# The opening of a two-block transformer kernel: order of squares and roots, halves of the first weight block, order of the token parts

## The edit

ScalarE loads one table by hand at the start, and each root stands directly behind its square. The first weight block is loaded by two transfers, each of four of the eight row groups of 128, on two semaphores. It is parted in four quarters (four row groups by 256 columns) in place of four chunks of 128 columns. ScalarE makes the first two token parts, the first quarter, the other four token parts, and then the other quarters; VectorE makes the low parts of all tokens first and then those of the quarters. TensorE waits inside a job for the quarter that the next four row groups need. Near the end of the kernel, one semaphore is folded into another.

```diff
+FIRST = ((0, 0), (4, 0), (0, 2 * P), (4, 2 * P))
 ...
-                sp_q.dma_start(blk(q % W_HELD, [KD, W_COLS]), block_of(w_in, i * W_COLS)).then_inc(S(f"w_in_loaded{q}"), 16)
+                if q == 0:
+                    for half in range(2):
+                        ks = slice(4 * half, 4 * half + 4)
+                        sp_q.dma_start(blk(0, [KD, W_COLS])[:, ks, :], block_of(w_in, i * W_COLS)[:, ks, :])\
+                            .then_inc(S(("w_in_loaded0", "w_in_rest0")[half]), 16)
+                else:
+                    sp_q.dma_start(blk(q % W_HELD, [KD, W_COLS]), block_of(w_in, i * W_COLS)).then_inc(S(f"w_in_loaded{q}"), 16)
 ...
+            nc.scalar.preload_act_table_set("sqrt_and_others")
+            act.wait_ge(S("eps_ready"), 1)
             for t in range(3):
                 n = ROWS[t]
                 src = h[:, t, :] if t < 2 else hM[0:META, :]
                 act.wait_ge(S(f"h_loaded{t}"), 16)
                 link(nc.scalar.activation(nat[0:n, t, :], src, ACT.Square, accum_out=stat[0:n, t:t + 1]))
-            act.wait_ge(S("eps_ready"), 1)
-            for t in range(3):
-                n = ROWS[t]
                 nc.scalar.activation(stat[0:n, 3 + t:4 + t], stat[0:n, t:t + 1], ACT.Sqrt, scale=1.0 / D,
                                      bias=epsc[0:n, :]).then_inc(S("rms_ready"), 1)
 ...
+            def first_high(part):
+
+                k0, c0 = FIRST[part]
+                act.wait_ge(S(("w_in_loaded0", "w_in_rest0")[k0 // 4]), 16)
+                nc.scalar.activation(w_slice(W_HELD, 0, W_COLS, R32)[:, k0:k0 + 4, c0:c0 + 2 * P],
+                                     w_slice(0, 0, W_COLS)[:, k0:k0 + 4, c0:c0 + 2 * P], ACT.Copy)\
+                    .then_inc(S("w_in_high"), 1)
 ...
-            in_high(0)
             for j in range(6):
+                if j == 2:
+                    first_high(0)
                 act.wait_ge(S("hnT_ready"), j + 1)
                 t, k0 = j // 2, 4 * (j % 2)
                 cs = slice(COL0[t], COL0[t] + ROWS[t])
                 nc.scalar.activation(hnTh[:, k0:k0 + 4, cs], hnT[:, k0:k0 + 4, cs], ACT.Copy).then_inc(S("hnT_high"), 1)
+            for part in range(1, 4):
+                first_high(part)
 ...
-            nc.scalar.activation(geluy[:, :, 0:P], geluy[:, :, 0:P], ACT.Gelu_apprx_tanh).then_inc(S("gelu0_made"), 1)
+            nc.scalar.activation(geluy[:, :, 0:P], geluy[:, :, 0:P], ACT.Gelu_apprx_tanh).then_inc(S("evac2_a"), 1)
 ...
-            in_low(0, [0])
+            def first_low(part):
+
+                k0, c0 = FIRST[part]
+                dve.wait_ge(S("w_in_high"), part + 1)
+                nc.vector.tensor_tensor(w_slice(0, 0, W_COLS, R32)[:, k0:k0 + 4, c0:c0 + 2 * P],
+                                        w_slice(0, 0, W_COLS)[:, k0:k0 + 4, c0:c0 + 2 * P],
+                                        w_slice(W_HELD, 0, W_COLS, R32)[:, k0:k0 + 4, c0:c0 + 2 * P],
+                                        ALU.subtract).then_inc(S("w_in_split"), 1)
+
             for j in range(6):
                 dve.wait_ge(S("hnT_high"), j + 1)
 ...
-            in_low(0, range(1, 4))
+            for part in range(4):
+                first_low(part)
 ...
-            dve.wait_ge(S("gelu0_made"), 1)
-            dve.wait_ge(S("evac2_a"), 8)
+            dve.wait_ge(S("evac2_a"), 9)
 ...
-                    pe.wait_ge(S("w_in_split"), 4 * q + (c0 // P + 1 if kind == "T" else 4))
+                    if q:
+                        pe.wait_ge(S("w_in_split"), 4 * q + (c0 // P + 1 if kind == "T" else 4))
 ...
                 for k in range(KD):
+                    if q == 0 and k % 4 == 0:
+
+                        pe.wait_ge(S("w_in_split"), c0 // (2 * P) * 2 + k // 4 + 1)
                     for i, (wh, xh) in enumerate(((True, True), (True, False), (False, True))):
 ...
-            pe.wait_ge(S("evac2_a"), 8)
+            pe.wait_ge(S("evac2_a"), 9)
```

## The computation

```python
def rmsnorm(x, g):
    xf = x.astype(jnp.float32)
    y = xf * lax.rsqrt(jnp.mean(xf * xf, axis=-1, keepdims=True) + EPS)
    return (y * g.astype(jnp.float32)).astype(x.dtype)

def hybrid_mixer(hn, w_in, ...):
    proj = hn @ w_in            # 272 x 1024 times 1024 x 3088
    ...                         # stick-breaking attention, gated linear attention
    return jnp.concatenate([sb_o, gla_o], axis=-1) @ w_out

h = h + hybrid_mixer(rmsnorm(h, norm1_g[l]), w_in[l], ...)
h = h + peer_ffn(rmsnorm(h, norm2_g[l]), ...)     # 128 experts gathered for each token
# then a second block: window attention and a linear recurrence, a dense feed-forward layer
```

## Baseline

| | us |
|---|---|
| runs before, median (lowest to highest) | 1222.47 (1219.06 to 1224.85) |
| profiled execution, its own time | 1221.3 |
| its span in the trace | 1219.6 |
| PE busy | 1044.0 (86%) |
| DVE busy | 692.4 (57%) |
| ACT busy | 542.9 (45%) |
| POOL busy | 503.1 (41%) |
| chain that ended last, by engine | PE 46%, DMA 24%, POOL 11%, ACT 6%, DVE 6%, issue 5% |

### Its profile

One profiled execution on the slowest core, in us unless ns is written; L12 is line 12 of the kernel. 1 busy time (PEld: TensorE's weight loads), 2 busy tenths in 40 slices (PEclk: granted clock), 3 DMA queues, 4 the chain that ended last, 5 costly groups with the idle time before them and its releaser, 6 DMA issues.

```text
span 1219.6 us, 12981 instructions
## 1 busy us (share of the span) xinstructions
PE 1044.0 (86%) x4248; PEld 642.1 (53%) x4248; DVE 692.4 (57%) x1558; ACT 542.9 (45%) x1333; POOL 503.1 (41%) x555
## 2 busy tenths in 40 slices
PE   4989998799988967997667788898986887999996
PEld 4777757344433322552223244443536745998995
DVE  6342224687786655477457766665444654744743
ACT  5333333588554433354246434445332722634542
POOL 1000100777777776777457777776750000000000
PEclk9988798799999998999899999999998987999999
DMA  9421400999999999999999999999985310455420
GB/s 354 173 82 39 168 18 1 349 409 410 408 407 409 409 405 406 409 409 401 403 408 410 409 409 409 409 409 409 406 314 207 138 37 34 150 195 207 175 102 34
DMA packets 106430, 345.77 MB, mean 284 GB/s; under 512 B 10128, under 2 KB 10144, under 8 KB 106240
## 3 DMA queue, kind: packets, MB, share of 16 engines
q0 software_dynamic: 73856, 268.73, 55.5%
q1 hardware_dynamic: 32512, 76.27, 17.1%
HBM read 343.92 MB, written 1.05 MB: 283 GB/s over the span
## 4 chain that ended last, share of the span: by engine, by line
PE 46%; DMA 24%; POOL 11%; ACT 6%; DVE 6%; issue 5%; SPq 0%; DVEq 0%; POOLq 0%
DMA wblk<-in_expert_u,small 23%; PE banks L1668 12%; PE banks L1908 10%; PE banks L1653 8%; PE banks L2043 8%; POOL wblk L528 6%; POOL wblk L522 5%; PE banks L2000 2%; PE banks L1820 2%; DVE wblk L1327 2%; PE banks L1897 1%; PE banks L1803 1%; DMA wblk<-in_w_in 1%; ACT area L777 1%; ACT L772 1%
## 5 line engine op out<-in xcount | busy, mean ns | idle before, releaser
L1908 PE MATMUL banks<-wblk,area 128*128 128x512 f32 x1024 | 510.8, 629 | 108.3 <-ACT area L777 96.4
L1327 DVE SCALAR_TENSOR_TENSOR wblk<-wblk,banks 128x1024 f32<-128x1024 f32 x256 | 312.3, 1220 | 237.7 <-DMA wblk<-in_expert_u,small 237.2
L1908 PEld LDWEIGHTS banks<-wblk,area 128*128 128x128 f32 x1024 | 182.0, 194 | 352.1 <-ACT area L777 194.2
L528 POOL DMA_INDIRECT wblk<-in_expert_v,small x256 | 244.3, 954 | 122.4 <-PE banks L1908 67.3
L522 POOL DMA_INDIRECT wblk<-in_expert_u,small x256 | 241.4, 943 | 121.9 <-issue 70.5
L772 ACT ACTIVATE small<-small 128x1 f32<-128x1 f32 x256 | 51.6, 201 | 327.1 <-DVE wblk L1327 326.5
L777 ACT ACTIVATE area<-ident,small 128x128 f32<-128x128 f32 x256 | 102.9, 402 | 10.4 <-PE banks L1908 2.1
L2043 PE MATMUL banks<-area_r 128*128 128x256 f32 x512 | 95.0, 288 | 2.2 <-DVE area_r L1558 2.2
L1668 PE MATMUL banks<-wblk_r,area_r 128*128 128x512 f32 x384 | 87.8, 389 | 0.0
L2043 PEld LDWEIGHTS banks<-area_r 128*128 128x128 f32 x512 | 82.3, 197 | 2.8 <-DVE area_r L1558 2.6
L1668 PEld LDWEIGHTS banks<-wblk_r,area_r 128*128 128x128 f32 x384 | 71.8, 188 | 14.7
(11 more groups left out here) (290 smaller groups left out, 1220.6 us busy)
## 6 DMA issues: line engine op xcount, KB each, us to landing
wblk<-in_w_ff SPq DMA_DIRECT2D x16, 2048.0 KB, 8.3
wblk<-in_w_in SPq DMA_DIRECT2D x8, 2048.0 KB, 12.6
wblk<-in_w_out SPq DMA_DIRECT2D x4, 2048.0 KB, 8.2
wblk<-in_w_peer_q SPq DMA_DIRECT2D x4, 2048.0 KB, 16.4
wblk<-in_expert_u,small POOLq DMA_INDIRECT x256, 15.7
wblk<-in_expert_v,small POOLq DMA_INDIRECT x256, 15.6
area<-in_w_in SPq DMA_DIRECT2D x1, 3072.0 KB, 51.6
row<-in_rows SPq DMA_DIRECT2D x1, 2564.0 KB, 20.4
```

The source lines that it names most:

```text
L528: nc.gpsimd.indirect_dma_start(out=vring[r % RING], out_offset=None, in_=expert_v, in_offset=bass.IndirectOffsetOnAxis(ap=uidx[:, u % 3, k ...
L1327: nc.vector.scalar_tensor_tensor(out=uring[r % RING], in0=uring[r % RING], scalar=1.0, in1=dot_banks(u // HEADS)[:, :], op0=ALU.mult, op1= ...
L1908: ins = nc.tensor.matmul(pairs[t][:, 512 * half:512 * half + 512], diag_of[t][:, r % DIAGS, :], vring[r % RING][:, 512 * half:512 * half + ...
```

## Timing with the edit

Change in run time: -0.28%.

| | before | after |
|---|---|---|
| median of 20 runs, us (lowest to highest) | 1219.63 (1216.84 to 1224.85) | 1216.52 (1212.41 to 1221.84) |
| ratio after to before, 95% interval | | 0.9972 (0.996 to 0.9985) |
| span of the profiled execution, us | 1219.6 | 1215.9 |
| first projection matmul, us | 20.63 | 16.27 |

The account below looks back on a forecast made before the run. The prediction took the kernel as bound by the opening up to the first projection matmul at 20.63 us, then by TensorE's own work to 70 us. Its sum was 1222.5 - 3.1 = 1219.4 us; it predicted 1219.3 us, range 1215 to 1223.

Parts of the forecast that it names:

- the gain of some 3 us lies in the opening and that nothing behind it is worth anything: Opening before the first projection matmul: 3.1 us gained; nothing removed behind it, the folded semaphore near the end worth nothing.
- The forecast's own sum: Whole kernel: 1222.5 - 3.1 = 1219.4 us, while the time predicted was 1219.3 us.
- The start at 17.5 us, 3.1 us ahead,: First projection matmul: the first quarter's subtraction ends near 17.5 us, 3.1 us ahead of 20.63.
- The scaling of the third token tile: Opening, third scaling: ends near 10.2 us in place of 12.95, its root ending near 9.2.
- The six gain multiplications: VectorE in the opening: they fill 12.95 to 16.19 us before and would end near 13.5.
- the rest followed at nearly the sizes forecast: VectorE behind the multiplications: 2.78 us for the tokens, ending near 16.3, then 1.22 us for the first quarter.
- the later stages move by the same amount: Behind the first projection matmul: later stages hang on the projections and should start earlier by the same 3.1 us.
- the other quarters of the first block come in time for TensorE: First projection: other quarters take 1.2 us each, while a job of 24 matmuls takes over 3 us.
- The way to the other side, up to four more table loads of 1.28 us,: Opening: squares and roots don't share the loaded table; the start falls some 2 us behind today's, time 1224.5 us.

## Looking back

### Why the prediction was right in its time and off in its steps

The main cause of the 0.28%: the first projection matmul starts earlier, at 16.27 in place of 20.63 us in the pair of traces. Not all of that is the change, as the tokens' second tile landed 0.48 us earlier in the trace after. Counted from the square of that tile, the start comes after 14.29 and 13.81 us in two executions of the kernel before and after 10.41 us in the kernel after, which is 3.4 to 3.9 us earlier. It does so because two chains of nearly the same length were shortened at once. Through the first weight block: it landed at 13.0 to 13.3 us, ScalarE rounded all four chunks in 3.90 us, and only then the tokens; the start followed the landing by 7.3 us where this chain ended last. Through the tokens: three squares, a table load of 1.28 us, three roots, and everything behind them. With the early table and each root behind its square, and nothing else changed, the start came at 19.68 us and the time was 0.9995 (0.9983 to 1.0007) of before; with the whole change except these roots it came at 19.97 us, ratio 0.9987 (0.9973 to 1.0001). With the roots and the new order of the rounding, the block in one transfer and in its old chunks, it came at 16.69 us, ratio 0.9967 (0.995 to 0.9984), and again 10.41 us behind the second square.

- **That the gain of some 3 us lies in the opening and that nothing behind it is worth anything** was right: 1219.3 us was forecast from a before of 1222.5, the median of three runs; 20 runs gave 1219.63 before and 1216.52 after, 3.1 us apart. The forecast of the difference held, the level was 2.8 us too high because that of before was. The forecast's own sum gives 1219.4 us, 0.1 more than was forecast.
- **The start at 17.5 us, 3.1 us ahead,** was the mis-sized term: it came at 16.27, 4.36 us ahead. The scaling of the third token tile was put at 10.2 us and ended at 9.66; 0.48 us of this is the earlier landing of the second tile, which is luck and not the change as far as the runs show. The six gain multiplications were taken at the 3.24 us that they fill in the trace before, but the last of them waited for TensorE's turns, which ended at 16.01 us. In the kernel after the tiles come one by one ahead of the multiplications, and these ran in 2.72 us without a gap. So they ended at 12.31 in place of 13.5 us, and the rest followed at nearly the sizes forecast (2.68 and 1.15 us for 2.78 and 1.22). The 3.1 us were also counted from a start that the block's chain had set. The tokens' chain alone would have given 20.15 us there (13.81 behind the second square at 6.34), so the forecast shortened it by 2.7 us, and it became 3.40 shorter.
- **That the later stages move by the same amount** holds between the first gather and the end, which is 1005.5 to 1005.8 us in eight traces. It can't be read between the first matmul and the first gather of expert rows: in the pair of traces the lead was 4.4 us at the start, 5.1 at the second-last job of 24 matmuls of the projection, 2.6 at the last and 3.6 at the first gather. That stretch varies by 2.9 us between two executions of the unchanged kernel, and goes with the granted clock (0.73 to 0.85 of full speed from 80 to 130 us, with 196.2 us at the lowest and 191.3 at the highest). A lead of 3.4 us would be a ratio of 0.9972, the measured one, and a lead of 3.9 us 0.9968; both lie inside the measured interval of 0.996 to 0.9985. So nothing need be given back in the stretch; whether something is, is not settled.
- **That the other quarters of the first block come in time for TensorE** was right: its chain has no gap from 16.27 to 72.72 us. But parting the block in quarters and its transfer in halves isn't needed for the early start. With the block in one transfer it came at 16.74 us, as the first quarter then held the tokens back by some 0.5 us; with that quarter also moved behind the tokens it came at 16.33 us. The time of that kernel was 0.995 (0.9932 to 0.9967) of before; whether the halves cost something is open.
- **The way to the other side, up to four more table loads of 1.28 us,** didn't occur: the opening has one load, at 0.81 us, and squares and roots alternate behind it. The Trainium skill, "ScalarE: Activation LUTs", section "Table sets: the hidden batching unit", has the rule to batch calls by set and not by function; the trace agrees, as alternating two functions cost no load here. The same page of the Trainium skill, section "What ACT_TABLE_LOAD costs", states 1283 ns for a load and about 1380 ns of draining beside it. The trace before shows the 1.28 us and not the draining: the load began at 8.68 us, 0.02 us behind the read of the last square's sum, and the first root at 9.98, 0.02 us behind the load. The measurement decides here.

The rows of the trace before on which the second and the last point rest: the read of the last square's sum, TensorE's turns, and the last three gain multiplications, which waited 0.16 us for a turn.

```profile
8.48 0.18 ACT L576 ACTIVATION_READ_ACCUMULATOR area<-area 16x1 f32 x1
...
11.40 4.61 PE L1617 MATMUL banks<-ident,area 128*128 128x128 f32 x24 [11.40 <-DVE area L994]
...
15.09 1.19 DVE L1000 TENSOR_TENSOR area<-banks,col 128x512 f32<-128x512 f32 x3 [0.16 <-PE banks L1617]
```

### What to carry to other kernels

Ahead of a late start look for the second chain before sizing a change: the chain of waits shows only the one that ended last, and with either chain shortened alone the first matmul still came at 19.7 and 20.0 us here (0.94 us of the 0.95 gained in the first case is an earlier landing of the block), with both at 16.3 to 16.7. ScalarE rounded a late-landing block ahead of small token parts: with the early roots alone these had their multiplications done at 12.50 us and waited for the block until 16.31. Such an engine should be given the small parts first; that reordering, with squares and roots behind one table load, gave the whole lead, and splitting the transfer and the block added nothing that the runs show. A span of a group that has waits inside it is no size for the changed kernel: the multiplications filled 3.24 us before and ran in 2.72 after.

### What the runs showed of the hardware that was not expected

The landing of the first transfers differs between executions, though the same transfers of the tokens are issued first in all eight kernels traced: the first square began between 4.28 and 4.79 us. In two executions of the unchanged kernel the second square began at 6.34 and 6.70 us, and the first weight block of 2 MB landed at 13.33 and 13.0 us. In the other two traces in which ScalarE waited for the whole block it landed at 12.39 and 12.26 us.

The granted clock in the records doesn't tell the pace of the first projection matmuls. Windows of the kernel before:

```profile
20.00:22.00 2.00, 1.37 (x6) 1.37 (x7) 2.00 (x5) 2.00 (x3) 0.95 (x1) 1.00 1.05 387
22.00:24.00 2.00, 2.00 (x12) 2.00 (x11) 2.00 (x3) 1.61 (x2) 0.00 (x0) 1.00 1.05 386
```

and of the kernel after:

```profile
16.00:18.00 2.00, 1.73 (x8) 1.76 (x9) 2.00 (x3) 0.84 (x2) 0.00 (x0) 0.50 1.06 388
18.00:20.00 2.00, 2.00 (x11) 2.00 (x11) 2.00 (x4) 1.59 (x2) 0.00 (x0) 0.50 1.05 386
```

Before, the clock reads 1.00 (2.4 GHz) and 18 matmuls take 3.37 us, 187 ns each; after, it reads 0.50 (1.2 GHz) and 19 take 3.73 us, 196 ns each. The idle time ahead of them was 4.61 and 4.88 us. From 22 us on the kernel after reads 1.00 as well, and there the same matmuls take 105 ns:

```profile
22.00:24.00 2.00, 2.00 (x19) 2.00 (x18) 2.00 (x2) 0.32 (x1) 0.00 (x0) 1.00 1.06 390
```

So the matmuls of the kernel before ran at the slow pace under a record of full speed. How long the slow pace lasts differs between executions. The first 96 matmuls of the unchanged kernel, in the first trace and in the second:

```profile
20.63 14.63 PE L1653 MATMUL banks<-area_r,wblk_r 128*128 128x256 f32 x96 [4.61 <-DVE area_r L1019]
...
20.51 13.29 PE L1653 MATMUL banks<-area_r,wblk_r 128*128 128x256 f32 x96 [4.13 <-DVE area_r L1019]
```

These 1.34 us are nearly half of the 2.9 us by which the stretch from the first matmul to the first gather differs between the two.
